# Attention's first two units loaded a pair earlier, and a combine with its third group on ScalarE and its sample values in two column groups

**Profile.** How to read it: one execution, slowest core, us unless ns; L and a number is a source line. 1 busy time by engine, 2 the same in 40 slices (tenths; PEclk the granted TensorE clock), 3 DMA queues, 4 the chain that set the end, 5 groups by cost and what they waited for, 6 DMA issues and landing times.

```text
span 3193.8 us, 50407 instructions
## 1 busy us (share of the span) xinstructions
PE 3107.6 (97%) x19946; PEld 2897.6 (91%) x19946; DVE 1616.9 (51%) x3146; ACT 862.9 (27%) x2166; POOL 202.2 (6%) x271
## 2 busy tenths in 40 slices
PE   9999988869999999999999999899999999999999
PEld 7877778749999999999898998888889999999999
DVE  6573738767544445447331312366766454444454
ACT  6333436614111111114122131434544111111110
POOL 0000001003000000003000000001112000000000
PEclk9999999989999999999999999999999999999999
DMA  6222256476211111110223222477561111111111
GB/s 233 89 94 100 71 180 180 134 256 249 105 53 39 39 39 53 53 53 32 104 72 113 88 100 95 162 232 238 197 223 64 40 48 58 53 39 39 39 39 53
DMA packets 152851, 331.12 MB, mean 104 GB/s; under 512 B 18544, under 2 KB 71952, under 8 KB 136776
## 3 DMA queue, kind: packets, MB, share of 16 engines
q1 hardware_dynamic: 134856, 200.23, 18.6%
q0 software_dynamic: 17856, 128.98, 11.3%
HBM read 255.19 MB, written 101.76 MB: 112 GB/s over the span
## 4 chain that ended last, share of the span: by engine, by line
PE 87%; DVE 5%; DMA 3%; ACT 2%; SPq 2%; issue 1%; DVEq 0%; ACTq 0%
PE ps L1032 63%; PE ps L1054 17%; PE ps L1157 1%; DMA ret_s<-zS 1%; DMA chunk<-g_cols 1%; PE ps L1045 1%; PE ps L1141 1%; PE ps L1338 1%; DVE sc L1501 1%; ACT sc L817 1%; DVE al L1512 1%; PE ps L1333 1%; DVE hL L1393 0%; DMA cb<-acc_rows 0%; PE ps L1128 0%
## 5 line engine op out<-in xcount | busy, mean ns | idle before, releaser
L1032 PE MATMUL ps<-hH,wH 128*128 128x344 f32 x2880 | 921.1, 320 | 2.2 <-issue 1.6
L1032 PE MATMUL ps<-hH,wL 128*128 128x344 f32 x2880 | 919.1, 319 | 0.0
L1032 PE MATMUL ps<-hL,wH 128*128 128x344 f32 x2880 | 918.3, 319 | 0.0
L1032 PEld LDWEIGHTS ps<-hH,wH 128*128 128x128 f32 x2880 | 541.8, 188 | 4.4 <-issue 3.0
L1032 PEld LDWEIGHTS ps<-hH,wL 128*128 128x128 f32 x2880 | 541.0, 188 | 0.0
L1032 PEld LDWEIGHTS ps<-hL,wH 128*128 128x128 f32 x2880 | 539.9, 187 | 0.7
L1387 DVE TENSOR_TENSOR wL<-raw,wH 128x2048 fp32r<-128x2048 f32 x121 | 278.8, 2304 | 335.6 <-ACT wH L718 335.4
L718 ACT ACTIVATE wH<-raw 128x2048 fp32r<-128x2048 f32 x122 | 231.1, 1910 | 744.9 <-PE ps L1032 662.0
L1032 PE MATMUL ps<-hidH,wH 128*128 128x344 f32 x1056 | 339.1, 321 | 0.0
L1032 PE MATMUL ps<-hidH,wL 128*128 128x344 f32 x1056 | 338.2, 320 | 0.0
L1032 PE MATMUL ps<-hidL,wH 128*128 128x344 f32 x1056 | 338.1, 320 | 0.0
(11 more groups left out here) (193 smaller groups left out, 3728.9 us busy)
## 6 DMA issues: line engine op xcount, KB each, us to landing
raw<-in_w POOLq DMA_DIRECT2D x122, 1024.0 KB, 5.1
qkv_rows<-ot SPq DMA_DIRECT2D x72, 256.0 KB, 2.0
zS<-in_state_in SPq DMA_DIRECT2D x32, 512.0 KB, 4.8
ret_s<-zS SPq DMA_DIRECT2D x32, 512.0 KB, 5.2
kv_s<-in_cache SPq DMA_DIRECT2D x2, 8160.0 KB
qkv<-qkv_rows SPq DMA_DIRECT2D x48, 256.0 KB, 4.2
g_cols<-rw SPq DMA_DIRECT2D x48, 172.0 KB, 2.3
v_rows<-rw SPq DMA_DIRECT2D x32, 256.0 KB, 2.1
```

What stands on the lines that cost most here:

```text
L1032: mm = pe.matmul(out, lhs[k][a], rhs[k][b], start=(k == 0 and q == 0), stop=(k == n - 1 and q == 2))
```

**Timings so far.**

| what | value |
|---|---|
| time, median of 3 runs | 3197.39 us (3196.64 to 3198.97) |
| time of the profiled execution | 3195.52 us |
| its span in the profile | 3193.8 us |
| TensorE matmul busy | 3107.6 us (97%) |
| VectorE busy | 1616.9 us (51%) |
| ScalarE busy | 862.9 us (27%) |
| attention's first and last aq tile | 445.8 and 623.6 us |
| combine: the cp tiles | 651.8 to 705.2 us |

**Reference program.**

```python
def mixer_a_prompt(h, w_qkv, q_norm, k_norm, w_o):
    q, k, v = a_project(h, jnp.arange(S), w_qkv, q_norm, k_norm)
    for g in range(N_GROUPS):
        acc, m, l = dilated_band_attention(q[:, :, g], k[:, :, g], v[:, :, g],
                                           DILATIONS[g], WINDOWS[g] // DILATIONS[g])
...
    o = combine_groups(accs, ms, ls).astype(h.dtype).reshape(B, S, A_HEADS * A_HEAD_DIM)
    return o @ w_o, rows

def combine_groups(accs, ms, ls):
    m_all = jnp.stack(ms)
    w = jnp.exp(m_all - jnp.max(m_all, axis=0))
    num = jnp.einsum('gbshd,gbsh->bshd', jnp.stack(accs), w)
    den = jnp.sum(jnp.stack(ls) * w, axis=0)
    return num / den[..., None]
```

**Patch.** Three things are done.

- The first two attention units are loaded in front of the stores of the last of the nine projection passes. Their slots (3 and 2, as the slots are now taken from the end) and the prompt's mask now lie where no buffer in use at that time lies.
- In the combine, VectorE multiplies groups 0 and 1 by their weights and ScalarE multiplies group 2, one head at a time.
- The sample product of 64 rows by 512 columns becomes two products of 64 rows by 256 columns, the second in rows 64 to 127 of the PSUM bank. The softmax's division is applied to the weights before they are transposed, and no longer at the end.

```diff
+def unit_slot(a):
+    return QS - 1 - a % QS
...
-    maskP = sb("maskP", [P, 2 * P], scope=B2)
     maskD = sb("maskD", [P, P], scope=B2)
-    qkv = sb("qkv", [P, QS, 3, AW], scope=B2)
...
+    sb("pad_attention", [P, 460], scope=B2)
+    qkv = sb("qkv", [P, QS, 3, AW], scope=B2)
+    maskP = sb("maskP", [P, 2 * P], scope=B2)
...
             for n in range(TILES):
                 pp, m, b = n // MT, M_ORDER[n % MT], n % QB
+                if n == TILES - MT:
+                    for q in range(QB):
+                        sp.wait_ge(stored[q], 16 * (stores_to((G - 1) * 3 * MT, q) + 1))
+                    for a in range(2):
+                        at_load(a, (0, 1), aqk_loaded)
+                        at_load(a, (2,), av_loaded)
+                    sp.dma_start(maskP[:, :], c["maskP"]).then_inc(table_loaded, 16)
...
-            for b in range(QB):
-                sp.wait_ge(stored[b], 16 * (stores_to((G - 1) * 3 * MT, b) + 1))
-            for a in range(QS):
+            for a in range(2, QS):
                 at_load(a, (0, 1), aqk_loaded)
                 at_load(a, (2,), av_loaded)
...
-            for m in range(NP // P):
+            def tile_exp(m):
                 act.wait_ge(c_max, 3 * m + 3)
                 act.activation(cw[:, m % 2, :, :], cw[:, m % 2, :, :], ACT.Exp).then_inc(cw_exp, 1)
+
+            tile_exp(0)
+            for m in range(NP // P):
+                act.wait_ge(c_step, 4 * m + 4)
+                for hh in range(H):
+                    part = cb[:, m % CS, 2, hh, 0:DH]
+                    mult = act.activation(part, part, ACT.Copy, scale=cw[:, m % 2, 2, hh:hh + 1])
+                mult.then_inc(cw_exp, 1)
+                if m + 1 < NP // P:
+                    tile_exp(m + 1)
                 if m:
                     act.wait_ge(co_turned, m)
...
-                pe.matmul(ps[0:64, 7, :], bT[:, 0, m, :], bV[:, m, 0, :], start=(m == 0), stop=False)
-                mm = pe.matmul(ps[0:64, 7, :], bT[0:83, 1, m, :], bV[0:83, m, 1, :], start=False, stop=(m == NS - 1))
+                for rows, tl in ((slice(0, P), 0), (slice(0, 83), 1)):
+                    for half in range(2):
+                        mm = pe.matmul(ps[64 * half:64 * half + 64, 7, 0:AW // 2], bT[rows, tl, m, :], bV[rows, m, tl, half * (AW // 2):(half + 1) * (AW // 2)],
+                                       start=(m == 0 and tl == 0), stop=(m == NS - 1 and tl == 1))
...
+            dve.wait_ge(b_step, 3)
+            ts(bP[:, 0:211], bP[:, 0:211], bl[:, 2:3], None, ALU.mult).then_inc(b_step, 1)
...
-                for g in range(G):
+                for g in range(2):
                     tt(cb[:, c_, g, :, 0:DH], cb[:, c_, g, :, 0:DH],
...
+                dve.wait_ge(cw_exp, 2 * m + 2)
...
-            stt(out=bA[:, :], in0=ps[0:64, 7, :], scalar=bl[:, 2:3], in1=bD[:, :], op0=ALU.mult, op1=ALU.mult).then_inc(b_diag, 1)
+            tt(bA[:, :], ps[:, 7, 0:AW // 2], bD[:, :], ALU.mult).then_inc(b_diag, 1)
```

More of the change, by code:

```diff
@@ L245, in trunk @@
     bT = sb("bT", [P, 2, NS, NS * H], scope=B)
-    bD = sb("bD", [NS * H, AW], scope=B)
-    bE = sb("bE", [NS * H, NS], scope=B)
-    bA = sb("bA", [NS * H, AW], scope=B)
+    bD = sb("bD", [P, AW // 2], scope=B)
+    bE = sb("bE", [P, 2, NS], scope=B)
+    bA = sb("bA", [P, AW // 2], scope=B)
     B.close()
@@ L474, in _, with pieces, at_load @@
                     sp.dma_start(xr[part, r % 3, :], c["x_rows"][rows, :]).then_inc(xr_loaded[r % 3], 16)
+            def pieces(src, a):
+                g, i = a // 8, a % 8
+                if g == 0:
+                    return [(slice(0, P), src[i * P:(i + 1) * P, :])]
+                if g == 1:
+                    return [(slice(0, P), src.rearrange("(l r) n -> r l n", r=4)[i // 2, i % 2 * P:(i % 2 + 1) * P, :])]
+                by_residue = src.rearrange("(l r) n -> r l n", r=16)
+                return [(slice(q * 64, (q + 1) * 64), by_residue[2 * i + q, :, :]) for q in range(2)]
+            def at_load(a, tensors, loaded):
+                for s in tensors:
+                    for part, src in pieces(qkv_dram[a // 8, s, NS:T, :], a):
+                        sp.dma_start(qkv[part, unit_slot(a), s, :], src).then_inc(loaded[a % QS], 16)
             qk_tiles = 0
@@ L492, in _ @@
             sp.wait_ge(rope_done, G * 2 * MT)
-            sp.dma_start(maskP[:, :], c["maskP"]).then_inc(table_loaded, 16)
             sp.dma_start(maskD[:, :], c["maskD"]).then_inc(table_loaded, 16)
[L496 to L510, removed]
             def cache_rows(b, s):
@@ L554, in _ @@
                     sp.dma_start(bD[:, :], c["diagmask"]).then_inc(table_loaded, 16)
-                    sp.dma_start(bE[:, :], c["select"]).then_inc(table_loaded, 16)
+                    sp.dma_start(bE[:, :, :], c["select"]).then_inc(table_loaded, 16)
             for k in range(2):
@@ L828, in turned_odd @@
                     act.activation(pt[:, 2 * q:2 * q + 2, 1, :], src[:, :, 1, :], ACT.Copy).then_inc(pt_ready2, 1)
-            act.wait_ge(table_loaded, 32)
+            act.wait_ge(table_loaded, 16)
             def exps_half(a, half):
@@ L1108, in turn @@
                 for p in range(4):
-                    mm = pe.transpose(ps[:, 1, p * P:(p + 1) * P], qkv[:, k, 1, p * P:(p + 1) * P], ident[:, :])
+                    mm = pe.transpose(ps[:, 1, p * P:(p + 1) * P], qkv[:, unit_slot(f), 1, p * P:(p + 1) * P], ident[:, :])
                 mm.then_inc(k_turned, 1)
@@ L1113, in turn @@
                 for p in range(4):
-                    mm = pe.transpose(ps[:, 0, p * P:(p + 1) * P], qkv[:, k, 0, p * P:(p + 1) * P], ident[:, :])
+                    mm = pe.transpose(ps[:, 0, p * P:(p + 1) * P], qkv[:, unit_slot(f), 0, p * P:(p + 1) * P], ident[:, :])
                 mm.then_inc(q_turned, 1)
@@ L1157, in values @@
                             mm = pe.matmul(ps[:, 2, x * DH:(x + 1) * DH], pt[:, x, hf, :],
-                                           qkv[:, (k - 1 + hf) % QS, 2, hd * DH:(hd + 1) * DH],
+                                           qkv[:, unit_slot(a - 1 + hf), 2, hd * DH:(hd + 1) * DH],
                                            start=(hf == halves[0]), stop=(hf == 1))
@@ L1179, in _ @@
             pe.transpose(ps[0:64, 3, P:P + 83], bS[0:83, 1, :, :].rearrange("p b h -> p (b h)"), ident[0:83, 0:83]).then_inc(b_turned, 1)
-            pe.wait_ge(b_exp, 1)
+            pe.wait_ge(b_step, 4)
             pe.transpose(ps[:, 4, 0:64], bP[:, 0:P], ident[0:64, 0:64])
@@ L1209, in mixed @@
                     for p in range(4):
-                        mm = pe.matmul(ps[:, 7, p * NS:(p + 1) * NS], bA[:, p * P:(p + 1) * P], bE[:, :], start=True, stop=True)
+                        mm = pe.matmul(ps[:, 7, p * NS:(p + 1) * NS], bA[:, p % 2 * P:(p % 2 + 1) * P], bE[:, p // 2, :], start=True, stop=True)
                     mm.then_inc(b_out, 1)
@@ L1498, in masked @@
                 mask = maskD[:, :] if f >= 16 else maskP[:, w0:2 * P]
+                if f == 16 and half == 0:
+                    dve.wait_ge(table_loaded, 32)
                 dve.wait_ge(s_done, 2 * f + half + 1)
@@ L1529, in sample_scores @@
                         .then_inc(done, 1)
-            dve.wait_ge(table_loaded, 32)
+            dve.wait_ge(table_loaded, 16)
             keys(0)
@@ L1572, in normed_weights @@
                 c_, k, n = m % CS, m % 2, 4 * m
-                dve.wait_ge(cw_exp, m + 1)
+                dve.wait_ge(cw_exp, 2 * m + 1)
                 tt(cb[:, c_, :, :, DH], cw[:, k, :, :], cb[:, c_, :, :, DH + 1], ALU.mult).then_inc(c_step, 1)
@@ L1607, in combine @@
                     normed_weights(m + 1)
-                dve.wait_ge(cm_done, 4 * m + 3)
+                dve.wait_ge(cm_done, 3 * m + 2)
                 tt(cb[:, c_, 0, :, 0:DH], cb[:, c_, 0, :, 0:DH], cb[:, c_, 1, :, 0:DH], ALU.add).then_inc(cm_done, 1)
-                dve.wait_ge(cm_done, 4 * m + 4)
+                dve.wait_ge(cm_done, 3 * m + 3)
                 if m:
                     low_o(m - 1)
+                dve.wait_ge(cw_exp, 2 * m + 2)
                 tt(cp[:, :].rearrange("p (hp par d) -> p par hp d", hp=4, par=2),
@@ L1935, in tables @@
     out["blockmask"] = np.broadcast_to((b[None, :] == np.arange(NS)[:, None])[None], (P, NS, NS * H))
-    out["diagmask"] = h[:, None] == np.arange(AW)[None, :] // DH
-    out["select"] = b[:, None] == np.arange(NS)[None, :]
+    diagonal = h[:, None] == np.arange(AW)[None, :] // DH
+    out["diagmask"] = np.concatenate([diagonal[:, :AW // 2], diagonal[:, AW // 2:]], 0)
+    select = b[:, None] == np.arange(NS)[None, :]
+    out["select"] = np.stack([np.concatenate([select, 0 * select], 0), np.concatenate([0 * select, select], 0)], 1)
     return {k: np.ascontiguousarray(v, dtype=f) for k, v in out.items()}
```

**Forecast.** TensorE is 97% busy, but waits at attention's start for store and load, and in the combine engines work one behind the other. 3.1 + 2.7 + 3.7 = 9.5 us, 9 kept: 3188.3 us, 8 in 10 between 3185.3 and 3192.0.

**Effect.** Change in run time: -0.31%.

The changed kernel takes 3188.36 us (median of 10 runs, 3184.93 to 3191.4) against 3197.47 us for the kernel before on the same chips: 9.1 us less, a ratio of 0.9969 with a 95% interval of 0.996 to 0.9978. The profiled execution has a span of 3186.9 us, 6.9 us less than the one before.

The account below looks back on a forecast made before the run.

Parts of the forecast that it names:

- VectorE's multiplications of tiles 5 and 6: Combine: one of three multiplications (1.81 us on the chain) leaves VectorE, 0.6 us less for each tile.
- The start of attention: Between projection and attention: with two units loaded earlier only the last store's landing, about 2.3 us, remains; 3.1 us less.
- Tiles 2 to 4 of the combine: Combine: 0.6 us less for each of tiles 2 to 6, less 0.3 for a late load, 2.7 us in all.
- less 0.3 for one late load: Combine, tiles 2 to 6: deduction of 0.3 us from the multiplication gain for one late load, leaving 2.7 us.
- The sample products in column groups: Combine, tiles 4 to 7: two column groups halve the 1.86 us products, 0.93 us less each, 3.7 us in all.
- of the extra at half clock I count nothing, as the matmuls behind would stand at that clock instead: Sample products, 3.31 us at half clock against 1.86 at full: no gain was counted for that difference.
- The way to slower: Output projection: TensorE, left emptier, runs four blocks of 24 matmuls at half clock, costing 16 us, giving 3204 us; slower 0.03.
- Nothing later gives it back: Behind the combine: the FFN is one stretch of matmuls, so 9 of the summed 9.5 us are kept.

**Why the prediction was right, and where its steps were not.**

The time was forecast at 3188.3 us and came out at 3188.4. The sum held, several of its terms didn't, and their errors cancelled: that the two numbers agree to 0.1 us is luck. Forecast were 3.1 us at the start of attention, 2.7 from VectorE's multiplications and 3.7 from the sample products, and 2.4, 1.2 and 2.5 came; 3.3 us of half clock that went away, of which nothing had been counted, and 0.5 that came at another place make up most of the difference. The stretches below are from one profiled execution of each kernel.

**What made the kernel faster.** Of the 9.1 us between the last drain of the projection and the FFN, 6.8 lie between the first matmul of the output projection and that of the FFN (67.23 to 60.42 us), and 2.4 in front of attention. The 6.8 are, by the chain: the sample products of tiles 5, 6 and 7 of the combine (its eight tiles are counted from 0), 3.31 to 1.01, 3.14 to 1.02 and 1.86 to 1.02 us, together 5.3; VectorE's multiplications of tiles 5 and 6, 1.2; the transposes and the last product, 0.7; less 0.5 for the first 24 matmuls of the output projection, which took 4.49 instead of 4.00. Of the 5.3, the two column groups account for 2.5 (0.84 per tile, 1.86 to 1.02 at the same clock), and 2.7 is half clock that went away; 0.6 of the transposes' share (0.86 and 1.02 us to 0.66 each) is half clock too. It went because VectorE's shorter chain leaves TensorE waiting for 1.28 us and no longer 1.88 ahead of these tiles. Three runs show that. With the product in one piece again but the multiplication still on ScalarE, all products were at full clock. With the multiplication put back on VectorE too, so that only the early loads were left of the change, TensorE waited 1.89 us and the products of tiles 5 and 6 took 3.46 and 3.28 us. And in the kernel before with the idle time filled by seven useless matmuls, the products took 1.86 us each and the stretch 63.5 instead of 67.2 us. The wait is not all of it: with only the multiplication put back on VectorE and the column groups kept, half clock followed on one of two waits of 1.9 us. The Trainium skill (TensorE: Matmul & The Clock Gate, What's actually happening) says that the throttled state is the default and that activity releases it. The trace of the changed kernel agrees, with the granted clock at 0.50, its 1.2 GHz level, from 640 to 675 us, where TensorE is busy for at most 3.02 of every 5 us, and at 1.00, the 2.4 GHz level, from 680 us on, where the output projection's matmuls run.

**The start of attention: right, but sized too large.** Forecast was that with the rows of two attention units loaded early only the last store's landing is left, worth 3.1 us. It was worth 2.4 (6.27 to 3.88 us), and with the early loads undone it went back to 6.57. The landing took 2.42 us against the 2.3 it was given; the six semaphore updates behind it on ScalarE and the 0.28 us to TensorE had been left out. That the loads cost the projection nothing was right: its last 144 matmuls take 33.64 us with them and without. In the whole time the gain was not seen: without the early loads the changed kernel took 3188.1 us.

**Tiles 2 to 4 of the combine: wrong.** The forecast took 0.6 us off for each tile from the third on, less 0.3 for a late load, 1.5 us for the three. Counted from the last copy of attention, VectorE ended tile 4 only 0.3 us earlier (37.5 us and not 37.8), and with TensorE's part of that tile the stretch up to the output projection stayed at 40.4 and 40.5 us. The step that failed is "less 0.3 for one late load": VectorE's waits for the loaded values (cb) grew from 4.1 to 6.0 us, and the long load from 7.36 to 8.21. With a 1024 KB weight load held out of this stretch the waits were 4.3 us, the long load 6.63 and the stretch 38.7. The forecast had seen the full DMA engines for the first two tiles, and then let them end too soon. With the multiplication put back on VectorE the stretch was 42.0 us, 1.5 more, so VectorE seems not to be out of the path altogether; but the kernel before, which has that multiplication on VectorE too, took 40.4.

**VectorE's multiplications of tiles 5 and 6: right.** Forecast was 0.6 us less for each; they went from 1.81 to 1.20 and 1.21 us. The division that moved to the sample's weights, 0.32 us on VectorE, fell into its wait for cb as forecast (1.51 us of wait before, 1.28 after).

**The sample products in column groups: right in size, wrong on the clock.** The forecast was 0.93 us for each of tiles 4 to 7. At full clock it is 0.84 for three of them and nothing for tile 4, whose product takes 1.91 us at half clock against 1.86 at full clock. The Trainium skill (TensorEngine Tiling (Array Packing), Key Properties) says that different tiles of the array can work in parallel. The trace agrees, 1.86 to 1.02 us at full clock. The step that failed is "of the extra at half clock I count nothing, as the matmuls behind would stand at that clock instead". For tiles 5 and 6 they didn't: 4.00 and 7.77 us, full clock, before and after, so the 3.3 us of half clock in the products and transposes of the kernel before were a gain. A change of VectorE's had moved TensorE's clock. For tile 4 they did, in part: its shorter product gained nothing, and the 24 matmuls behind it took 4.49 us instead of 4.00.

**The way to slower: seen, at a small size.** TensorE, emptier after the change, was to run the output projection's blocks of 24 matmuls at half clock: four blocks, 16 us more (the chain has five, 4.00, 4.00, 7.77 for two and 3.99, so some 20 us). One block did, in part, for 0.5 us here and for up to 1.7 in the three other kernels with column groups (4.49, 5.52, 5.69 and 5.70 us; 4.00 in all four with one product). The granted clock over 670 to 675 us was 0.66 before:

```profile
670.00:675.00 5.00, 4.17 (x8) 1.16 (x8) 4.79 (x14) 0.71 (x2) 0.00 (x0) 0.66 0.73 241
```

and 0.50 after:

```profile
670.00:675.00 5.00, 3.02 (x12) 1.48 (x12) 4.09 (x13) 2.48 (x11) 0.00 (x0) 0.50 0.83 276
```

(PE, PEld, DVE, ACT and POOL busy, granted clock, DMA share, GB/s.) That the column groups cause this is likely but not shown: all four kernels with them were at 0.50 over these 5 us, but so was one of the four with one product, the one with the idle time filled.

**"Nothing later gives it back": right, and incomplete.** The FFN gave nothing back. But 1.6 us of waits in the loop of the retention projection, further back, whose code wasn't touched, vanished. TensorE's program has 32 more instructions ahead of that loop. The profile calls the waits "issue", time in which the engine waited for nothing it shows; between 1760 and 2040 us the kernel before loads 19 packets on the instruction queue q8 and the changed one none, and the same split, 18 or 19 against none, holds in all eight kernels. So they are likely waits for instructions; that is not shown.

**What to carry to other kernels.**

Where two engines take turns, shortening one can be worth more than its own time: here 1.2 us of VectorE's work brought another 3.3 on TensorE, because behind TensorE's shorter wait (1.28 us instead of 1.88) the clock did not fall; look at the granted clock of the first operations behind each wait. In a stretch where the DMA engines are full, work taken off an engine can turn into a wait for the next load (here VectorE's waits grew by 1.9 us), so count it as nothing until a load is moved. And when a change adds or removes instructions ahead of a long loop, compare the loop's own waits, and the packets of the instruction queue, in both traces before a few microseconds are put down to the change's idea.

**What the runs showed of the hardware that was not expected.**

- Waits of 1.9 us on TensorE ahead of the combine's sixth and seventh tile (5 and 6) were followed by half clock in five of six cases, waits of 1.28 us in none of eight.
- Identical loop code on TensorE had "issue" waits of 0, 1.6 to 2.2 or 7.1 us, with 19978, 19946 or 19974 instructions in TensorE's program. In the four kernels with waits the queue q8 loaded 18 or 19 packets of instructions between 1760 and 2040 us, in the four without it loaded none. In the kernel whose idle time was filled the waits cost more than the clock brought back: 3.75 us gained between the first matmuls of the output projection and of the FFN, 5.5 us lost in the loop.
- ScalarE's scaling of one head, 128 by 64 elements, took 0.33 us by itself and 2.02 us for eight in a row, 0.25 each, against 0.68 us for VectorE's multiplication of all eight heads. It costs nothing here only because ScalarE has the time.
